# Retention's keys and output turned by transposing transfers instead of TensorE, from the third block on

### What does this kernel compute?

```
q = rotary(q, positions); k = rotary(k, positions) * (RET_DK ** -0.5)     # 4 heads of 256
scores = einsum('bnihd,bnjhd->bnhij', qc, kc) * d_intra                   # chunks of 64
y_intra = einsum('bnhij,bnjhe->bnihe', scores, vc)                        # v: 4 heads of 512
# over the chunks, in order
y     = einsum('bihd,bhde->bihe', qi * xi, state)
state = state * gamma_chunk + einsum('bjhd,bjhe->bhde', ki * zeta, vi)
r = head_group_norm(y_intra + y_inter, ret_gn_g)                          # per head, times a gain per channel
y_ret = (silu(g) * r) @ w_ret_o                                           # 2048 -> 1024
```

### Which lines change?

1. From block 2 on (`TURN = 2`), TensorE no longer turns keys and retention's output. SyncE issues transposing transfers from SBUF to SBUF instead: per head 2 for the keys, each 128 x 512 (`turn_k`), and 4 for RB, each 128 x 512 (`turn_r`). They stand at fixed places among the weight loads. What waited for ScalarE's copies now waits for their semaphores.
2. ScalarE's `kz_out` and `rt_out` run in blocks 0 and 1 alone, and there without scales, in one instruction and two. The decay scale zs goes into `v_out` (all blocks), and the mask is divided by it; the gain `gng` is multiplied into the "ro" weights when they are cast, in block 0, by VectorE instead of ScalarE. Their write-backs are issued by ScalarE later, together.
3. VectorE's mask instruction of 128 x 128 loses its scalar.

```diff
@@ _consts
-        own = np.exp(-lg[h] * (j + 1.0)) / 16.0
+        own = np.exp(-lg[h] * 256.0)
@@ build_nc
+        kz_here, rt_here = sem("k_turned"), sem("r_turned")
         def by_dve(k):
-            return JOBS[k][0] == 0 and WALL[JOBS[k][1]][0] == "uv"
+            return JOBS[k][0] == 0 and WALL[JOBS[k][1]][0] in ("uv", "ro")
+        def k_turned(b, h):
+            if b < TURN:
+                return P.freed(("kt", b, h))
+            return kz_here, 32 * (4 * (b - TURN) + h + 1)
+        def r_turned(b, h):
+            if b < TURN:
+                return P.full(("rt", b, h, 1))
+            return rt_here, 64 * (4 * (b - TURN) + h + 1)
@@ tensor
-                    if part == 1 and tt == 2 and h >= 1:
+                    if part == 1 and tt == 2 and h >= 1 and b < TURN:
                         turned(b, h - 1)
...
                 pe.wait_ge(qk_made, 4 * (n + 1))
+                if b < TURN:
                     (the 8 transposes of KT, moved in)
...
-                    pe.wait_ge(*P.freed(("kt", b, h)))
+                    pe.wait_ge(*k_turned(b, h))
...
-                    else:
+                    elif b < TURN:
                         turned(b, h - 1)
...
+                if b < TURN:
                     (the waits for rt, moved in)
+                else:
+                    pe.wait_ge(*r_turned(b, 3))
@@ scalar
-                act.activation(out=VV[:, tt, :], in_=bank(key)[:], func=AF.Copy).then_inc(P.free_sem(key), 1)
+                act.activation(out=VV[:, tt, :], in_=bank(key)[:], func=AF.Copy, scale=pc("zs", 2 * h + tt % 2)).then_inc(P.free_sem(key), 1)
...
-                    for e in range(2):
-                        ins = act.activation(out=RTT[:, h * 4 + 2 * i + e, :], in_=o[:, e, :], func=AF.Copy, scale=pc("gng", h * 4 + 2 * i + e))
-                    ins.then_inc(P.free_sem(key), 1)
+                    act.activation(out=RTT[:, h * 4 + 2 * i:h * 4 + 2 * i + 2, :], in_=o, func=AF.Copy).then_inc(P.free_sem(key), 1)
...
-                act.activation(out=kz[:, 0, :, :], in_=kb[:, 0, :, :], func=AF.Copy, scale=pc("zs", 2 * h))
-                act.activation(out=kz[:, 1, :, :], in_=kb[:, 1, :, :], func=AF.Copy, scale=pc("zs", 2 * h + 1)).then_inc(P.free_sem(key), 1)
+                act.activation(out=KZ, in_=bankb(key).rearrange("p (t d) -> p t d", t=4), func=AF.Copy).then_inc(P.free_sem(key), 1)
...
-                    if h == H:
-                        cast(b, 45)
-                            if h >= 1 and tt == 1:
+                            if h >= 1 and tt == 1 and b < TURN:
                                 rt_out(b, h - 1)
-                        kz_out(b, h)
+                        if b < TURN:
+                            kz_out(b, h)
...
-                    for i in range(46, 56):
+                    if b == 0:
+                        for i in range(44, 52):
+                            write_back(i)
+                    for i in range(52, 56):
                         cast(b, i)
@@ vector
-                dve.tensor_copy(out=WR[:, wslot[staged[i]], :], in_=stage_of(i)).then_inc(dve_cast, 1)
+                if WALL[i][0] == "ro":
+                    tt2(WR[:, wslot[staged[i]], :].rearrange("p (k c) -> p k c", k=16), stage_of(i).rearrange("p (k c) -> p k c", k=16),
+                        pc("gng").unsqueeze(2).broadcast_to([128, 16, 128]), ALU.mult).then_inc(dve_cast, 1)
+                else:
+                    dve.tensor_copy(out=WR[:, wslot[staged[i]], :], in_=stage_of(i)).then_inc(dve_cast, 1)
...
-                    stt(SD[:, c, 256:384], bank(key)[:, 256:384], G128[h], MK[:, h, 0:128], ALU.mult, ALU.mult).then_inc(P.free_sem(key), 1)
+                    tt2(SD[:, c, 256:384], bank(key)[:, 256:384], MK[:, h, 0:128], ALU.mult).then_inc(P.free_sem(key), 1)
...
-                    dve.wait_ge(*P.full(("rt", pb, ph, 1)))
+                    dve.wait_ge(*r_turned(pb, ph))
...
+                if b == 0:
+                    cast(44)
+                    cast(45)
                 (x_cast of the next block)
+                if b == 0:
+                    for i in range(46, 50):
+                        cast(i)
                 for m in range(8):
                     (the gate of "ro" column m)
+                    if b == 0 and m < 2:
+                        cast(50 + m)
@@ gpsimd, rotated
+                if which == 1 and n > 4 * TURN:
+                    pool.wait_ge(kz_here, 32 * (n - 4 * TURN))
@@ sync
+            def turn_k(b, h):
+                n = 4 * b + h
+                pb, ph = (b, h - 1) if h else (b - 1, 3)
+                sp.wait_ge(*P.full(("pk", pb, ph, 0 if last(pb) else 1, 1)))
+                sp.wait_ge(qk_made, 4 * (n + 1))
+                for d in range(2):
+                    sp.dma_start_transpose(out=KZ[:, :, d * 128:(d + 1) * 128], in_=KT[:, d, :]).then_inc(kz_here, 16)
+            def turn_r(b, h):
+                n = 4 * b + h
+                for tt in range(4):
+                    sp.wait_ge(rb_made, 4 * n + tt + 1)
+                    sp.dma_start_transpose(out=RTT[:, 4 * h:4 * h + 4, tt * 128:(tt + 1) * 128], in_=RB[:, tt, :]).then_inc(rt_here, 16)
...
+                if b >= TURN:
+                    if name[0] == "v" and name[1] >= 1 and name[2] == 0:
+                        turn_k(b, name[1] - 1)
+                    if name[0] == "g" and name[1] >= 2 and name[2] == 0:
+                        turn_r(b, name[1] - 2)
+                    if name == ("ga", 1):
+                        turn_k(b, 3)
+                    if name == ("ga", 2):
+                        turn_r(b, 2)
+                    if name == ("ro", 0):
+                        turn_r(b, 3)
```

More of the change, by code:

```diff
@@ L23 @@
 NSLOT = 6
+TURN = 2
 def _wall():
@@ L132, in _consts @@
     gc = [float(g) for g in np.exp(lg * 256.0)]
-    g128 = [float(g) for g in np.exp(-lg * 128.0)]
     invf = 10000.0 ** (-np.arange(128, dtype=np.float32) / np.float32(128))
-    return mk.astype(np.float32), zs.reshape(128, 8).astype(np.float32), ex.reshape(128, 8).astype(np.float32), gc, g128, invf.astype(np.float32)
+    return mk.astype(np.float32), zs.reshape(128, 8).astype(np.float32), ex.reshape(128, 8).astype(np.float32), gc, invf.astype(np.float32)
 def _pack_params(inp):
@@ L566, in scores @@
                 pe.wait_ge(qk_made, 4 * (n + 1))
-                key = ("kt", b, h)
-                take(key)
-                o = bankb(key).rearrange("p (t d) -> p t d", t=4)
-                for tt in range(4):
-                    for d in range(2):
-                        ins = pe.transpose(o[:, tt, d * 128:(d + 1) * 128], KT[:, d, tt * 128:(tt + 1) * 128], IDB[:])
-                ins.then_inc(P.full_sem(key), 1)
+                if b < TURN:
+                    key = ("kt", b, h)
+                    take(key)
+                    o = bankb(key).rearrange("p (t d) -> p t d", t=4)
+                    for tt in range(4):
+                        for d in range(2):
+                            ins = pe.transpose(o[:, tt, d * 128:(d + 1) * 128], KT[:, d, tt * 128:(tt + 1) * 128], IDB[:])
+                    ins.then_inc(P.full_sem(key), 1)
                 for c in range(2):
@@ L675, in _ @@
                     xt(b + 1)
-                for h in range(H):
-                    for i in range(2):
-                        pe.wait_ge(*P.freed(("rt", b, h, i)))
+                if b < TURN:
+                    for h in range(H):
+                        for i in range(2):
+                            pe.wait_ge(*P.freed(("rt", b, h, i)))
+                else:
+                    pe.wait_ge(*r_turned(b, 3))
                 for m in range(8):
@@ L983, in _ @@
                             ga_tanh(b, 4 + tt)
-                            cast(b, 41 + tt)
+                            if tt < 3:
+                                cast(b, 41 + tt)
                         if h >= 1 and tt in (1, 2):
```

12 lines of the change are left out of this document (6 added, 6 removed).

### Where does the old version spend its time?

The page is one execution under the profiler, slowest core; times in us unless marked ns, Lnnn a source line. Parts: engine busy times, 40 slices in busy tenths (PEclk is TensorE's granted clock), DMA queues, the critical chain, the costliest instruction groups (busy, mean ns, idle before and its releaser), DMA issues.

```text
span 3218.5 us, 53019 instructions; the slowest of 8 cores (3198.7 to 3218.5 us)
## 1 busy us (share of the span) xinstructions
PE 3010.1 (94%) x16350; PEld 1399.8 (43%) x16350; DVE 1910.2 (59%) x3105; ACT 1453.3 (45%) x2229; POOL 1272.7 (40%) x1354
## 2 busy tenths in 40 slices
PE   4599777899999999999999999999999999999897
PEld 2244333444444444444444444444444444444343
DVE  3453455663776557654677548765586547764485
ACT  3477346553453425454353425535263533534251
POOL 6134124263345433264343624365233643443131
PEclk9799888999999999999999999999999999999998
DMA  9799999756764558455685558554594566553543
GB/s 295 244 308 318 303 303 312 266 177 207 188 179 157 182 201 216 162 195 191 178 185 177 174 186 220 171 183 155 201 222 146 184 203 190 159 188 129 170 143 116
DMA packets 194336, 650.47 MB, mean 202 GB/s; under 512 B 21648, under 2 KB 54416, under 8 KB 181904
## 3 DMA queue, kind: packets, MB, share of 16 engines
q1 hardware_dynamic: 154032, 516.26, 53.0%
q0 software_dynamic: 26352, 81.01, 7.6%
q10 hardware_dynamic: 13680, 49.81, 3.9%
HBM read 528.29 MB, written 85.46 MB: 191 GB/s over the span
## 4 chain that ended last, share of the span: by engine, by line
PE 74%; DMA 10%; ACT 5%; DVE 4%; issue 3%; POOL 2%; another core or an unknown queue 1%; ACTq 0%; DVEq 0%; SPq 0%; POOLq 0%
PE PS L462 36%; PE PS L560 10%; PE PS L771 8%; PE PS L684 6%; DMA Y<-weights 4%; PE PS L699 3%; PE PS L734 3%; ACT WR L804 2%; DMA FR<-weights 2%; DMA WR<-weights_bf 1%; DMA RET<-weights 1%; PE PS L612 1%; PE PS L593 1%; PE PS L608 1%; PE PS L741 1%
## 5 line engine op out<-in xcount | busy, mean ns | idle before, releaser
L462 PE MATMUL PS<-BA,WR 128*128 128x512 bf16 x3328 | 747.4, 384 | 31.0 <-DVE FR L1112 24.7
L462 PE MATMUL PS<-BB,WR 128*128 128x512 bf16 x3072 | 696.7, 382 | 24.2 <-ACT XFS L840 9.0
L1112 DVE SCALAR_TENSOR_TENSOR FR<-PS,PAR,FR 128x511 f32<-128x511 f32 x704 | 508.7, 747 | 75.1 <-ACT ZHT L1063 37.0
L462 PEld LDWEIGHTS PS<-BA,WR 128*128 128x128 bf16 x3328 | 328.2, 99 | 439.0 <-issue 59.0
L462 PEld LDWEIGHTS PS<-BB,WR 128*128 128x128 bf16 x3072 | 299.8, 98 | 380.7 <-issue 36.8
L560 PE MATMUL PS<-WR,BB 128*128 128x512 bf16 x2048 | 453.7, 380 | 4.3 <-DVE XFS L1109 2.7
L1529 POOL TENSOR_TENSOR RET<-FR 128x512 bf16<-128x512 f32 x176 | 224.6, 1276 | 497.6 <-ACT FR L1050 497.6
L1060 ACT ACTIVATE FR<-PS,PAR 128x512 f32<-128x512 f32 x352 | 272.9, 779 | 245.6 <-PE PS L462 216.8
L1529 POOL TENSOR_TENSOR RET<-XFS 128x512 bf16<-128x512 f32 x128 | 160.2, 1271 | 442.9 <-DVE XFS L1109 441.1
L560 PEld LDWEIGHTS PS<-WR,BB 128*128 128x128 bf16 x2048 | 199.5, 98 | 243.6 <-issue 10.7
L771 PE MATMUL PS<-WR,RET 128*128 128x512 bf16 x1320 | 288.8, 381 | 13.4 <-ACT WR L804 7.6
(11 more groups left out here) (156 smaller groups left out, 3875.8 us busy)
## 6 DMA issues: line engine op xcount, KB each, us to landing
WR<-weights_bf SPq DMA_DIRECT2D x651, 512.0 KB, 4.7
weights_bf<-WR ACTq DMA_DIRECT2D x95, 512.0 KB, 10.3
Y<-weights SPq DMA_DIRECT2D x33, 1024.0 KB, 10.7
RET<-weights SPq DMA_DIRECT2D x29, 1024.0 KB, 11.4
h_kept<-T POOLq DMA_DIRECT2D x32, 512.0 KB, 6.1
T<-h_kept SPq DMA_DIRECT2D x32, 512.0 KB, 8.5
GV<-rowvecs POOLq DMA_DIRECT2D x31, 512.0 KB, 7.7
RET<-UM SPq DMA_DIRECT2D x112, 135.0 KB, 7.4
```

Of the source, the lines that this page charges most:

```text
L462: ins = pe.matmul(out, lhsT=W[:, kt, cols], rhs=X[:, kt, :], start=kt == 0, stop=kt == 7)
L1112: return dve.scalar_tensor_tensor(out=out, in0=in0, scalar=scalar, in1=in1, op0=op0, op1=op1)
```

### How long did it take before?

| | us |
|---|---|
| median of 3 timed runs | 3228.55 |
| the three runs | 3216.86, 3228.55, 3619.64 |
| profiled execution, its own time | 3220.09 |
| its span, core 1 | 3218.5 |
| spans of the 8 cores | 3198.7 to 3218.5 |

### Faster or slower?

New time over old: 0.9941, so faster.

| | before | changed |
|---|---|---|
| median of 23 runs each, us | 3222.81 | 3202.36 |
| profiled execution, its own time, us | 3220.09 | 3198.86 |
| its span, slowest core, us | 3218.5 | 3197.3 |
| mean of the 8 cores' spans, us | 3209.9 | 3182.0 |

The ratio of the times is 0.9941, with an interval of 0.9923 to 0.9959: about 19 us less, within 2%. The forecast was 3191 us, 29 us less, with a range of 3175 to 3290; the gain is two thirds of the forecast one. Runs in which a die was disturbed are left out of every ratio and mean here; the medians are over all.

The account below looks back on a forecast made before the run. From block 2 on TensorE bounds the kernel, with 366.9 us of work in a 368 us period; DMA binds the first 600 us. 3220.1 - 32.2 (transposes) + 3 (block 0) = 3191 us, range 3175 to 3290.

Parts of the forecast that it names:

- The transposes are worth 0.89 + 0.45 us per head: Heads of blocks 2 to 7: output and key transposes leave TensorE, 1.34 us per head, 24 heads, 32.2 us less.
- Nothing else is late next: Steady regime from block 2: work added off TensorE costs nothing until TensorE waits; relief of ScalarE and PSUM banks counted none.
- Latency of the keys and of the output: Keys have 16.1 us and land after 8.4; output has 17.4 and lands after 7.8 to 10; both fit.
- Throughput: Heads: six transfers at 1.4 us take 8.4 us of the 12.0 DMA has left per head, so hidden.
- Its bound of 0.83 for the share: DMA share in the heads of the changed profile: 0.50 + 8.4 / 25.3 = 0.83 or less.
- the upper bound: Transfer broken into 256-byte runs: 512 packets at GpSimd's queue price, 4.8 us each; not excluded.
- the two pages: Skill pages on DMA transposes: 261 GB/s, about 0.5 us per transfer, against 1309 ns per tile, about 5.2 us for four.
- Issue: SyncE's queue: falls behind if issuing one transfer takes over 3.9 us; nearest copies took 0.59 us to issue.
- Block 0, +3 us: Block 0: eight casts on VectorE and moved write-backs cost 3 us, bounds -4 and +8.
- The first (latency): Head's first sum: keys arrive late, 1.7 us per head, 41 us in all, giving 3232 us; chance 0.08.
- The second's threshold: Head loop from block 2: transfers outrun idle DMA from 2.0 us each, the excess over 12.0 lost per head; chance 0.21.
- The third: First two blocks: TensorE's waits on ScalarE go too, some 20 us, giving 3171; chance of over 2%: 0.03.

Follow-up runs that it names:

- The parts tested alone: Changed kernel with only the output, or only the keys, turned by transfers from block 2 on: 0.9973 and 0.9998 of the kernel before.
- the repeat: The changed kernel, unaltered, run once more on the chip of the next three runs: 0.9944 of the kernel before.
- the last kernel: Changed kernel with transfers from block 1 on, one h_make later on GpSimd, and one cast and one write-back moved in block 0: 0.9872, median 3187.76 us.
- GpSimd's order changed: Changed kernel with the second h_make of the next block moved on GpSimd behind the gate's operand: 0.992 of the kernel before.

### Why was the prediction right, and where it was not?

**The transposes are worth 0.89 + 0.45 us per head, all on the path: right.** The parts tested alone moved the steady stretch by 19.0 and 9.3 us of 21.4 and 10.8, and block 1 gave 5.0 to 5.3 of 5.4. The block period came to 363.0 us for the 362.6 forecast.

**Nothing else is late next: missed.** The prediction counted the relief of ScalarE and the banks at nothing, which was right, but it also let everything beside TensorE stay hidden when TensorE got 1.34 us per head shorter. It read waits and busy shares (GpSimd at 40%), and a busy share does not show a chain that ends where TensorE's ring of PSUM banks needs it. The chain of GpSimd's `h_make`, the gate's operand (L1643) and VectorE's gate of the convolution had 0.87 us of slack at the end of block 3's last head. Waits on it took 4.4 of the 32.2 us. Waits for weights grew by 1.7 and for v and g by 1.0, and waits on the gate (as the transposes that needed it are gone) and on ST shrank by 2.7, so that 4.4 us went in all (5.5 in the repeat, against the kernel without transfers).

**Latency of the keys and of the output: right, the size was off on the safe side.** The keys land 2.4 to 8.6 us after issue, not 4.6 to 17.2, and TensorE never waits for them; nor does it for the output, nor does VectorE's gate. SyncE's wait for the rotation is new, and holds up nothing that v's and g's products wait for:

```profile
SPq L1833 <- POOL RET L1554: 85.0, 24, 5.5
```

**Throughput: right, and in part by luck.** Over the steady stretch, mean of 8 cores, the busy time of all 16 DMA engines rose from 1268.9 to 1431.5 us, which is 162.6 / 144 = 1.1 us per transfer against the 1.4 taken. The prediction took 1.4 from a plain copy, with 0.36 and 4.8 left open on either side; nothing in it made the copy's price that of a transposition. (Its bound of 0.83 for the share adds to 0.50, but the weights' 13.3 us are 0.53 of the shorter 25.3, so its own terms give 0.86. It was 0.80.)

The packets explain why neither end of the range came. The change added (272669 - 194336) / 144 = 544 per transfer, nearly the 512 of the upper bound. All of them are packets of at most 256 bytes on SyncE's queue (q1), so a transfer does break into runs of 256 bytes. But these packets took 141.0 us of the 162.6, 0.98 us of all 16 engines or 15.7 us of one for each transfer: 0.029 us per packet. The 0.149 us from GpSimd's queue was a price for another kind of packet (81.01 MB / 26352, 3 KB each), not one for packets as such.

The case lies between the two pages. The estimate of 0.5 us from the Trainium skill, DMA: Bandwidth & Descriptors (Latency and other measured facts), was less than half of what was measured: 131 KB in 1.1 us are some 116 GB/s for a core, where the page has 261. And 5.2 us by the Trainium skill, VectorE: DVE Perf Modes (The three transpose paths), was no price of the DMA engines in this stream: a transfer of four tiles lands 2.4 us after issue at the fastest, 0.6 us per tile. The order that the second page gives, TensorE faster per tile, does hold (0.056 us); it decides nothing where TensorE is the bound and DMA is not.

**Issue: mis-sized.** 1.2 us each instead of 0.59. Six of them are 7.3 us of SyncE's time per head, far from the 3.9 us each from which it would decide.

**Block 0, +3 us: the size about right, the account of it incomplete.** The pair of profiles has +4.3 us on the mean core where the mix is read, of which 1.2 are left at the mark in block 0; the runs without transfers put the whole rest of the change at +5.1 (1.0). Both are under the 8 us at which the prediction would have called its account wrong. The cast itself is cheaper than the 2.7 us taken, when alone:

```profile
333.31 2.29 DVE L1122 TENSOR_TENSOR WR<-RET,PAR 128x2048 bf16<-128x2048 f32 x1 [20.36 <-DMA RET<-weights]
...
335.86 16.46 PE L699 MATMUL PS<-RET,WR 128*128 128x512 bf16 x64 [13.08 <-DVE WR L1122]
353.04 3.61 PE L699 MATMUL PS<-RET,WR 128*128 128x512 bf16 x16 [0.73 <-DVE WR L1122]
...
366.84 1.89 PE L714 MATMUL PS<-WR,UM 128*128 128x512 bf16 x8
```

But the load that it casts landed at 333.3 us where it had landed at 328.5, so TensorE waited 13.08 us and not 6.86 + 0.8. (Core 1 is the worst here: the mean of the eight cores is 9.8 us, against 6.6 before.) In the trace of the changed kernel DMA's share is 0.39 from 306 to 311 us, and three write-backs then go out together, at 312.5 to 313.5 us. The same window, changed and before:

```profile
306.00:311.00 5.00, 5.00 (x33) 2.56 (x31) 5.00 (x5) 1.88 (x4) 4.32 (x5) 1.00 0.39 116
...
306.00:311.00 5.00, 5.00 (x25) 2.29 (x24) 0.69 (x1) 2.15 (x4) 3.10 (x4) 1.00 0.98 357
```

The prediction had priced the moved write-backs by their bytes alone, 3.6 us at most and nothing at least; it did not see that DMA would stand partly idle before them. The product that reads the mix moved by 3.3 us on core 1. That the hole and the bunched write-backs make up the difference is read from the trace and was not isolated by a run of its own: the last kernel moves one write-back and one cast at once, and gains 2 to 4 us at this place.

**The sum.** Over the runs the gain was 19 us of the forecast 29. The step that is missing is least uncertain on the second chip. There the transfers gained 27.0 and not 32.2 us, the rest of the change cost 5.1 and not 3, and the slowest core lies 15.1 us above the mean of the eight where before had 10.9: -27.0 + 5.1 + 4.2 = -17.7 us. In the pair of profiles the parts differ: the mean of the spans has -27.9 us (-32.2 for the transposes, +4.4 for waits, +0.8 in the start, and 0.9 unaccounted for), the slowest core -21.2, with 15.3 us above the mean and 8.6 before.

The prediction took core 1's working for the slowest core's time. Why the changed kernel's slowest core stands further out is not shown. Its cores may be late for different reasons, so that the slowest of eight takes back part of what each gained; but the kernels with transfers from block 1 on and with GpSimd's order changed lie 10.1 and 10.5 us above their means, no more than before. The range was wide for the unknown price of a transfer; that the result lies in it does not bear out the 29 us.

**The rivals.** The first (latency) did not occur. It shows only in the kernel with twice the transfers, where TensorE waited 3.0 us at the state's increment. The second's threshold is borne out as far as the runs go: at 1.1 us per transfer v's and g's products wait for no weights, and at twice the transfers they do, 5.4 us on the mean core. Its slope was too steep there, 38 us for the 23 that came. The third did not occur: the mark in block 1 came at 929.4 us and not ahead of 928.6, and ScalarE's 93 us less busy time took none of TensorE's waits on ScalarE away in the steady stretch.

### What carries over to other kernels?

When one engine is the bound and has 366.9 of 368 us of work, time taken off it can come out almost whole, as the 28.4 of 32.2 us here. The shortfall was in chains that had little slack, so before forecasting, look on the other engines for chains whose end is within the removed time of where the bound engine needs them, however idle those engines are. Price a new kind of transfer from the nearest row of the same queue and packet size, and compare it with the idle time of the DMA engines in the very stretch. Where work is moved within a stretch that loads of weights bind, ask when the loads will start, and not only how long the work takes. And where the metric is the slowest core, say that a gain read on one core is not yet a gain of the slowest.

### What did the runs show that I had not expected?

- A transposing transfer of 128 x 512 bf16 from SBUF to SBUF breaks into some 544 packets, yet costs 1.1 us of DMA and lands in 2.4 us at the fastest; a plain copy of the same size inside SBUF took at least 4.6.
- The cast of 128 x 2048 with a gain per column block took 2.27 to 2.29 us on VectorE in the 48 of 64 cases (8 cores) in which GpSimd computed nothing beside it, against ScalarE's 1.91 without a gain; in the 16 in which GpSimd worked for two thirds of it or more, 2.95 to 4.47.
- ScalarE's evacuation of v with a scale from memory takes 0.69 us for 128 x 512 where it took 0.60 without one, 87.6 us against 76.1 for 128 instructions, and where ScalarE is not the bound that cost nothing that a run showed.
